# Block attention of a hybrid decoder step: one run of heads over all query blocks, index products and selection rounds shared out among the heads

## The chip, the cores and the metric

The kernel runs on one core of a Trainium2 chip. The metric is the device time of one execution in microseconds; the median of three runs of the kernel before is 3568.92 us (3568.15 to 3571.04). TensorE multiplies matrices, VectorE (DVE), ScalarE (ACT) and GpSimd (POOL) work on tensors, and SyncE (SP) issues the DMA transfers. Each engine works through its own list of instructions in order; semaphores tie the lists together.

## The reference

One step of a one-layer decoder with an RWKV branch, a sparse attention branch, gates and a ConvFFN, over a prompt of 16 + 1024 rows and 8 sequences of 8 new rows. The change touches the prompt's attention and two projections that share its stage. For the prompt rows, in blocks of 128 queries, this is computed:

```python
def indexer_topk(qi, wi, ki_all, q_pos, n_top):        # n_top = 256, 8 index heads of 64
    sc = jnp.einsum('bqhd,bsd->bqhs', qi, ki_all).astype(jnp.float32) * (D_IDX ** -0.5)
    score = jnp.einsum('bqhs,bqh->bqs', jax.nn.relu(sc), wi.astype(jnp.float32))
    score = jnp.where(vis, score, -jnp.inf)            # key position <= query position
    _, idx = lax.top_k(score, n_top)
    return idx, idx <= q_pos[None, :, None]

def sparse_attend(q, k_sel, v_sel, valid):             # 8 heads of 64, 4 key heads
    s = jnp.einsum('bqngd,bqknd->bqngk', qg, k_sel).astype(jnp.float32) * (HD_A ** -0.5)
    p = jax.nn.softmax(jnp.where(valid[:, :, None, None, :], s, -jnp.inf), axis=-1)
    return jnp.einsum('bqngk,bqknd->bqngd', p.astype(v_sel.dtype), v_sel)
```

The projections that share the stage are `rms_norm(x) @ w_in` for the 1792 columns of the RWKV branch, with `p_r + (prev - p_r) * mu` on them, and for the 2048 gate columns, over all 1104 rows.

## The kernel before

`program` runs stages one after the other: norm, attention projections, **`prompt_and_project`** (the stage of the change), sample scores, the RWKV stages, and a tail stage with the FFN. Each stage is one block of the program: no engine begins the next before all have ended this one.

`prompt_and_project` takes the queries in nine blocks j = 0 to 8 (`QB`), with m = 256, 1040, 1024, 896, 768, 640, 512, 384 and 128 keys; block 1 has 16 queries, the others 128. It weaves two jobs.

*Attention.* For each block and each chunk of up to 512 keys TensorE makes a dot product for each of the 8 index heads (L351, into two PSUM banks `PI`; two neighbouring heads lie in the lower and upper 64 rows of the array), ScalarE rectifies it into a ring `RL` of `NR` = 16 buffers (L462), and VectorE weighs it into `SCORE` (`weigh`, L558 and L560). `take` then runs 32 selection rounds for a block with more than 256 keys: MAX8 (L570) finds eight highest scores in a row and MATCH_REPLACE8 (L572) marks them; `choose` makes the mask (L578), or clears it where there are 256 keys or fewer (L581). For each of 8 heads TensorE computes scores (L371, into `PSC`, of which there is one set), VectorE adds the mask and finds the row's peak (`peak_of`, L591 and L595), ScalarE takes the exponential (L473), TensorE transposes (L387), ScalarE copies out (L483, L486) and TensorE multiplies with the values (L402). `normalise` (L603, L607) divides the block's rows, `flip` (L412) turns them, `place` (L499) copies them out and SyncE sends them.

*Projection.* 90 fill units (30 column tiles of 128, in three chunks of 368 rows, eight matmuls each, L338) use the banks `RW` and, where the scores leave it free, the third bank of `PSC`. ScalarE copies a unit out (`evacuate`, L445 to L452); GpSimd mixes each of the first 14 tiles (L527 to L538). SyncE loads the weights in pairs of tiles (`load`) and sends results (`sends`).

The order is written out by hand for each engine. TensorE: for block j first `dot_products(j + 1)` with one unit behind each chunk, `flip(j - 1)`, then `attention(j)`: scores of head 0, and for each head the scores of the next head, transposes with a fill unit between them, and values. Scores of head u + 1 wait until the peak search of head u is done:

```python
                        if u >= 1:
                            pe.wait_ge(peaked, u)
```

VectorE: `weigh(j + 1)`, then for each head of block j `peak_of(j, h)` and `EACH` = 3 rounds of block j + 1 (11 in the last head), then `normalise(j)` and `choose(j + 1)`. ScalarE follows TensorE. Three units are left for the end, and the last block's rows are turned behind them.

Of the kernel before, what the change touches and what calls it, by code (L numbers as in the profile page):

```python
# [21 lines left out]
HD = 64  # L22
# [189 lines left out]
def prompt_and_project(nc, I, T, xT, ya_dram, PM_dram, shift_out, gates, ident):  # L212
# [5 lines left out]
    with ExitStack() as sc:  # L218
# [35 lines left out]
        dots0 = [sum(8 * len(chunks(x)) for _, _, x in QB[:j]) for j in range(NQ + 1)]  # L254
        tiles0 = [sum(8 * len(groups(x)) + 1 for _, _, x in QB[:j]) for j in range(NQ + 1)]

        units = [0] * len(chunks(QB[0][2]))
        for j in range(NQ):
            if j + 1 < NQ:
                units += [0] * len(chunks(QB[j + 1][2]))  # L260
            units += [int(QB[j][2] > 1024)] * 8
        units = (units + [0] * NU)[:NU]
        second, turn = [], 1
# [6 lines left out]
        after_wide = max(u for u in range(NU) if units[u]) + 1  # L270
        bank = lambda u: PSC[:, 1024:1536] if second[u] else RW[:, :]

        with nc.Block() as block:
            @block.sync
            def _(sp):
# [5 lines left out]
                def sends(u):  # L281
                    t, j = u // 3, u % 3
                    if j == 2 and t >= NT:
                        sp.wait_ge(copied, u + 1)
                        sp.dma_start(gates[t - NT], PX[:, t % 2, 0:R]).then_inc(gate_out[t % 2], 16)
                    if j == 2 and t < NT:
                        sp.wait_ge(mixed, t + 1)
                        sp.dma_start(PM_dram[t], PMT[:, t % 2]).then_inc(pm_out[t % 2], 16)
                    if u % 6 == 5 and u // 6 + 2 < NU // 6:
                        load(u // 6 + 2)  # L290
# [11 lines left out]
                u = len(chunks(QB[0][2]))  # L302
                for v in range(u):
                    sends(v)
                for j in range(NQ):
                    n = 8 + (len(chunks(QB[j + 1][2])) if j + 1 < NQ else 0)
                    for v in range(u, min(u + n, NU)):
                        sends(v)
                    u += n
                    if j >= 1:  # L310
                        send_rows(j - 1)
                for v in range(u, NU):
                    sends(v)
                send_rows(NQ - 1)
# [8 lines left out]
            def _(pe):  # L323
                fill = iter(range(NU))

                def half(u, k0):
                    t, j = u // 3, u % 3
                    if k0 == 0:
# [5 lines left out]
                        if second[u] and v < first_wide <= u:  # L334
                            pe.wait_ge(peaked, 8 * WIDE[0] + 8)
# [7 lines left out]
                def dot_products(j):  # L343
                    i, n, m = QB[j]
                    dots = dots0[j]
                    for c, w in chunks(m):
                        for h in range(8):
                            if dots >= 2:
                                pe.wait_ge(rectified, dots - 1)
                            a = HD * (h % 2)  # L350
                            pe.matmul(PI[0:n, dots % 2, 0:w], T["QIT"][a:a + HD, h // 2, 128 * i:128 * i + n],  # L351
                                      T["KIT"][a:a + HD, c:c + w], start=True, stop=True).then_inc(dotted, 1)
                            dots += 1
                        u = next(fill)
                        half(u, 0)
                        half(u, 4)

                def attention(j):
                    i, n, m = QB[j]
                    tiles = tiles0[j]  # L360

                    def scores(h):
                        u, a, kv = 8 * j + h, HD * (h % 2), h // 4
                        if u >= 1:
                            pe.wait_ge(peaked, u)
                        if h == 0 and j in WIDE:
                            v = last_in(first_wide, 1)
                            if v >= 0:
                                pe.wait_ge(copied, v + 1)
                        for c, w in chunks(m):  # L370
                            last = pe.matmul(PSC[0:n, c:c + w], T["QT"][a:a + HD, h // 2, 128 * i:128 * i + n],  # L371
                                             T["KT"][a:a + HD, kv, c:c + w], start=True, stop=True)
                        last.then_inc(scored, 1)

                    scores(0)
                    for h in range(8):
                        u, a, kv = 8 * j + h, HD * (h % 2), h // 4
                        if h < 7:
                            scores(h + 1)
                        f = next(fill, None)  # L380
                        pe.wait_ge(expd, u + 1)
                        for b, (t, k) in enumerate(groups(m)):
                            if tiles:
                                pe.wait_ge(untiled, tiles)
                            for e in range(k):
                                w = min(128, m - 128 * (t + e))
                                last = pe.transpose(PT[0:w, e, 0:n],  # L387
                                                    P[0:n, u % 2, 128 * (t + e):128 * (t + e) + w],
                                                    ident[0:n, 0:n])
                            last.then_inc(tiled, 1)  # L390
                            tiles += 1
                            if f is not None and b < 2:
                                half(f, 4 * b)
                        if f is not None and len(groups(m)) == 1:
                            half(f, 4)
                        pe.wait_ge(untiled, tiles)
                        if h == 0 and j > 0:
                            pe.wait_ge(normed, j)
                        for t in range(-(-m // 128)):
                            w = min(128, m - 128 * t)  # L400
                            v = 128 * kv + a
                            last = pe.matmul(PO[0:n, HD * h:HD * h + HD], PTS[0:w, u % 2, t, 0:n],  # L402
                                             T["V"][0:w, t, v:v + HD], start=t == 0, stop=128 * t + w == m)
                        last.then_inc(summed, 1)

                def flip(j):
                    i, n, m = QB[j]
                    tiles = tiles0[j + 1] - 1
                    pe.wait_ge(normed, j + 1)
                    pe.wait_ge(untiled, tiles)  # L410
# [4 lines left out]
                dot_products(0)  # L415
                for j in range(NQ):
                    if j + 1 < NQ:
                        dot_products(j + 1)
                    if j >= 1:
                        flip(j - 1)  # L420
                    attention(j)
                for u in fill:
                    half(u, 0)
                    half(u, 4)
                flip(NQ - 1)

# [1969 lines left out]
```

## Time and profile before

| | us |
|---|---|
| median of three runs | 3568.92 (3568.15 to 3571.04) |
| the profiled execution | 3569.04 |
| span of its instructions | 3567.2 |
| TensorE busy, whole span | 3063.6 (86%) |
| VectorE busy, whole span | 1734.9 (49%) |
| stage of the change | 300.9 to 1189.7, 888.8 long |

### The profile page before, as it was taken

What the parts mean: (1) busy time and instruction counts of PE and PEld (TensorE: products, weight loads), DVE (VectorE), ACT (ScalarE), POOL (GpSimd) and SP (SyncE); (2) the same over time, 40 slices, a digit from 0 to 9 for tenths busy, and PEclk for the clock granted to TensorE, in tenths of its full rate; (3) what the DMA queues carried; (4) which work ended last, traced back from release to release, by engine and by line L of the source; (5) the groups of instructions that cost most, each with busy time, mean ns of one, the idle gap of its engine ahead of it and who ended that gap; (6) DMA issues with size and microseconds to landing.
All of it is one profiled execution on the core that took longest, in us unless ns stands there. A gap on an engine that the chain in (4) does not pass through costs nothing. (4 is left out here: it accounts for less than half of the span.)

```text
span 3567.2 us, 46676 instructions
## 1 busy us (share of the span) xinstructions
PE 3063.6 (86%) x18288; PEld 1912.8 (54%) x18288; DVE 1734.9 (49%) x2789; ACT 859.5 (24%) x1876; POOL 328.9 (9%) x354
## 2 busy tenths in 40 slices
PE   6887887899899588329996799996989999999998
PEld 4553444565555222129992456663556666556665
DVE  2003888887750155564445699698832221122111
ACT  1112212232222132322221123201223331014420
POOL 0000211220000000000000012200142330000000
PEclk9998888999999789669996899998988988999999
DMA  3001100010111331300000533333354441343332
GB/s 130 10 14 38 43 25 28 32 46 34 46 42 51 116 106 12 102 20 4 4 5 36 171 107 106 112 126 85 130 169 127 140 156 33 109 152 109 106 109 76
DMA packets 87426, 273.67 MB, mean 77 GB/s; under 512 B 22744, under 2 KB 44216, under 8 KB 75312
## 3 DMA queue, kind: packets, MB, share of 16 engines
q1 hardware_dynamic: 75696, 220.23, 18.8%
q0 software_dynamic: 11520, 50.54, 4.4%
q8 instruction: 145, 2.38, 0.3%
q14 instruction: 65, 0.53, 0.0%
HBM read 238.21 MB, written 32.32 MB: 76 GB/s over the span
## 5 line engine op out<-in xcount | busy, mean ns | idle before, releaser
L1717 PE MATMUL tl_P<-tl_XN,tl_WU 128*128 128x368 f32 x2112 | 691.6, 490 | 5.8 <-DVE tl_XN L2063 5.8
L1717 PEld LDWEIGHTS tl_P<-tl_XN,tl_WU 128*128 128x128 f32 x2112 | 414.2, 198 | 266.1 <-issue 32.3
L1729 PE MATMUL tl_P<-tl_HT,tl_WD 128*128 128x368 f32 x1056 | 335.1, 477 | 0.0
L338 PE MATMUL dp_RW<-xT,dp_W 128*128 128x368 f32 x784 | 270.8, 496 | 0.0
L1729 PEld LDWEIGHTS tl_P<-tl_HT,tl_WD 128*128 128x128 f32 x1056 | 202.5, 192 | 126.8 <-issue 3.6
L570 DVE MAX8 dp_top<-dp_SCORE 16x8 f32<-16x1040 f32 (+6 forms) x224 | 211.2, 943 | 68.4 <-issue 68.4
L338 PE MATMUL dp_PSC<-xT,dp_W 128*128 128x368 f32 x656 | 221.8, 489 | 0.0
L572 DVE MATCH_REPLACE8 dp_SCORE<-dp_top,dp_SCORE 16x1040 f32<-16x1040 f32 (+6 forms) x224 | 207.0, 924 | 0.0
L149 PE MATMUL pa_PG<-pa_W,xT 128*128 128x402 f32 (+1 forms) x576 | 203.4, 515 | 1.6 <-PEq L34 1.6
L338 PEld LDWEIGHTS dp_RW<-xT,dp_W 128*128 128x128 f32 x784 | 150.7, 200 | 88.0 <-issue 16.5
L1678 PE MATMUL tl_P<-tl_Z 128*128 128x368 f32 x384 | 128.4, 494 | 48.9 <-DVEq L2034 25.6
L371 PE MATMUL dp_PSC<-KT,QT 64*128 64x512 f32 (+5 forms) x240 | 106.7, 561 | 74.0 <-DVEq L597 74.0
L338 PEld LDWEIGHTS dp_PSC<-xT,dp_W 128*128 128x128 f32 x656 | 125.5, 198 | 74.8 <-issue 13.2
L149 PEld LDWEIGHTS pa_PG<-pa_W,xT 128*128 128x128 f32 (+1 forms) x576 | 110.5, 194 | 90.5 <-issue 20.9
L2010 DVE MAX8 tl_v<-tl_Z 128x8 f32<-128x4100 f32 x32 | 141.8, 4432 | 3.9 <-issue 2.2
L2013 DVE FIND_INDEX8 tl_i<-tl_v,tl_Z 128x8 uint32<-128x4100 f32 x32 | 141.5, 4423 | 0.0
L2000 POOL DMA_INDIRECT tl_Z<-in_cache_kv,tl_PHT x128 | 122.4, 956 | 204.7 <-PE tl_P L1782 168.6
L2016 DVE MATCH_REPLACE8 tl_Z<-tl_v,tl_Z 128x4100 f32<-128x4100 f32 x32 | 141.2, 4414 | 0.0
L1846 ACT ACTIVATE tl_SQ<-tl_X 128x368 f32<-128x368 f32 x48 | 24.5, 509 | 477.9 <-PE tl_P L1662 192.7
L1690 PE MATMUL tl_P<-tl_HT,tl_Z 128*128 128x368 f32 x384 | 126.0, 485 | 12.9 <-issue 12.9
L2052 DVE TENSOR_TENSOR tl_X<-tl_X,tl_P 128x368 f32<-128x368 f32 x24 | 12.9, 538 | 248.6 <-PE tl_P L1729 248.1
L1678 PEld LDWEIGHTS tl_P<-tl_Z 128*128 128x128 f32 x384 | 75.3, 199 | 102.2 <-DVEq L2034 31.1
(337 smaller groups left out, 4173.9 us busy)
## 6 DMA issues: line engine op xcount, KB each, us to landing
tl_WU<-in_wu SPq DMA_DIRECT2D x66, 1024.0 KB, 4.8
tl_WD<-in_wd SPq DMA_DIRECT2D x48, 704.0 KB, 4.0
dp_W<-in_w_rw SPq DMA_DIRECT2D x15, 1024.0 KB, 6.0
tl_Z<-in_wb SPq DMA_DIRECT2D x24, 512.0 KB, 3.8
tl_Z<-in_wo SPq DMA_DIRECT2D x24, 512.0 KB, 3.8
gates<-dp_PX SPq DMA_DIRECT2D x16, 552.0 KB, 2.9
tl_Z<-gates SPq DMA_DIRECT2D x48, 184.0 KB, 3.4
PM_dram<-dp_PMT SPq DMA_DIRECT2D x14, 552.0 KB, 3.0
```

Of the source, the lines that this page charges most:

```text
L149: last = pe.matmul(PG[0:n, c, 0:NC4], xT[:, k, r:r + n], W[:, k, NC4 * c:NC4 * c + NC4], start=k == 0, stop=k == KD - 1)
L338: last = pe.matmul(bank(u)[:, 0:w], W[:, t // 2 % 2, k, 128 * (t % 2):128 * (t % 2) + 128], xT[:, k, c:c + w], start=k == 0, stop=k == KD - 1)
L570: dve.max(top8[0:n, :], SCORE[0:n, 0:m])
L572: dve.match_replace(SCORE[0:n, 0:m], top8[0:n, :], SCORE[0:n, 0:m], TAKEN)
L1678: last = pe.matmul(out[:, 0:W], WM[:, i % 2, o:o + 128], YT[:, j, k, :], start=k == 0, stop=k == 3)
L1690: last = pe.matmul(out[:, 0:W], WM[:, i % 2, 128 * k:128 * k + 128], MT[:, k, :], start=k == 0, stop=k == KD - 1)
L1717: last = pe.matmul(out[:, 0:W], WU[:, i % 2, o:o + 128], XN[:, k, :], start=k == 0, stop=k == KD - 1)
L1729: last = pe.matmul(out[:, 0:W], WD[:, i % 3, 128 * e:128 * e + 128], HT[:, f, :], start=f == 0, stop=f == NF - 1)
L2000: pool.indirect_dma_start(out=KV[:, n % 16, t, :], out_offset=None, in_=I["cache_kv"], in_offset=bass.IndirectOffsetOnAxis(ap=PHT[:, 64 * ...
L2010: dve.max(v8[:, :], SC)
L2013: dve.max_index(i8[:, :], v8[:, :], SC)
L2016: dve.match_replace(SC, v8[:, :], SC, TAKEN)
```

## The change

All of it is in `prompt_and_project`. The 72 heads of the nine blocks become one run on each engine, numbered u = 8j + h.

- TensorE computes scores(u + 1) for every u, over a block's edge too; `flip` of the block before stands in head 1 of the next block.
- Index products are made for blocks with more than 256 keys only (blocks 1 to 7; `pieces`). Those of block 1 stand ahead of the heads with three units. Those of block j + 2 are shared out: in each head of block j one or two of them (`share`), on TensorE behind the next head's scores, on ScalarE behind the exponential, on VectorE behind the peak search.
- `SCORE` has two halves, `NR` is 6 and no longer 16.
- Selection: four rounds in every head (two calls of two) in place of three and eleven. `normalise` of the block before stands in head 0 of the next, between the two calls.
- Fill units: three ahead, two in each of heads 0 to 5, one in each later head, and nine behind the heads. The last `flip` and `place` stand ahead of these nine.
- SyncE loads the next pair of weights ahead of a tile's sends, and sends a block's rows in head 2 of the next.

```diff
-        EACH = 3
-        NR = 16
+        EACH = TOPK // 8 // 8
+        NR = 6
         RL = sb("RL", [128, NR, 512])
-        SCORE, MASK = sb("SCORE", [128, TP]), sb("MASK", [128, TP])
+        SCORE, MASK = sb("SCORE", [128, 2, TP]), sb("MASK", [128, TP])
...
+        NH = 8 * NQ
+        pieces = lambda j: [(c, w, h) for c, w in chunks(QB[j][2]) for h in range(8)] \
+            if j < NQ and QB[j][2] > TOPK else []
+        dots0 = [sum(len(pieces(x)) for x in range(j)) for j in range(NQ + 2)]
+        share = lambda j, h: range(len(pieces(j)) // 8 * h, len(pieces(j)) // 8 * (h + 1))
...
+        AHEAD = len(pieces(1)) // 8
+        fills = lambda u: 2 if u < 6 else 1
+        units = [0] * AHEAD
+        for u in range(NH):
+            units += [int(u + 1 < NH and QB[(u + 1) // 8][2] > 1024)] * fills(u)
...
+                    if u % 6 == 5 and u // 6 + 2 < NU // 6:
+                        load(u // 6 + 2)
...
+                def dot(j, p):
                     i, n, m = QB[j]
-                    dots = dots0[j]
+                    c, w, h = pieces(j)[p]
+                    dots = dots0[j] + p
+                    if dots >= 2:
+                        pe.wait_ge(rectified, dots - 1)
+                    a = HD * (h % 2)
+                    pe.matmul(PI[0:n, dots % 2, 0:w], T["QIT"][a:a + HD, h // 2, 128 * i:128 * i + n],
+                              T["KIT"][a:a + HD, c:c + w], start=True, stop=True).then_inc(dotted, 1)
+
...
+                def scores(u):
+                    j, h = u // 8, u % 8
+                    i, n, m = QB[j]
+                    a, kv = HD * (h % 2), h // 4
+                    if u >= 1:
...
+                for p in range(len(pieces(1))):
+                    dot(1, p)
+                    if p % 8 == 7:
+                        half(p // 8, 0)
+                        half(p // 8, 4)
+                scores(0)
+                for u in range(NH):
+                    j, h = u // 8, u % 8
+                    if u + 1 < NH:
+                        scores(u + 1)
+                    if h == 1 and j:
                         flip(j - 1)
-                    attention(j)
-                for u in fill:
-                    half(u, 0)
-                    half(u, 4)
+                    for p in share(j + 2, h):
+                        dot(j + 2, p)
+                    mine = list(of_head(u))
+                    for f in mine[1:]:
+                        half(f - 1, 0)
+                        half(f - 1, 4)
+                    values(u, mine[-1] if mine else None)
                 flip(NQ - 1)
+                for f in range(min(NU, first_fill[NH]), NU):
+                    half(f, 0)
+                    half(f, 4)
...
+                for p in range(len(pieces(1))):
+                    rectify(1, p)
+                    if p % 8 == 7:
+                        evacuate(p // 8)
+                for u in range(NH):
+                    j, h = u // 8, u % 8
+                    exponential(u)
+                    if h == 1 and j:
                         place(j - 1)
+                    for p in share(j + 2, h):
+                        rectify(j + 2, p)
+                    mine = list(of_head(u))
+                    for f in mine[1:]:
+                        evacuate(f - 1)
+                    untile(u)
+                    if mine:
+                        evacuate(mine[-1])
+                place(NQ - 1)
+                for f in range(min(NU, first_fill[NH]), NU):
                     evacuate(f)
...
+                def weigh(j, p):
                     i, n, m = QB[j]
+                    c, w, h = pieces(j)[p]
+                    dots = dots0[j] + p
+                    dve.wait_ge(rectified, dots + 1)
+                    rl, wi = RL[0:n, dots % NR, 0:w], T["WI"][0:n, i, h:h + 1]
+                    score = SCORE[0:n, j % 2, c:c + w]
+                    if h == 0:
+                        dve.tensor_scalar(score, rl, wi, None, ALU.mult)
...
                 dve.wait_ge(later_in, 16)
-                weigh(0)
-                if QB[0][2] > TOPK:
-                    take(0, TOPK // 8)
                 choose(0)
-                for j in range(NQ):
-                    ahead = j + 1 < NQ and QB[j + 1][2] > TOPK
-                    if j + 1 < NQ:
-                        weigh(j + 1)
-                    for h in range(8):
-                        peak_of(j, h)
-                        if ahead:
-                            take(j + 1, EACH if h < 7 else TOPK // 8 - 7 * EACH)
-                    normalise(j)
-                    if j + 1 < NQ:
+                for p in range(len(pieces(1))):
+                    weigh(1, p)
+                for u in range(NH):
+                    j, h = u // 8, u % 8
+                    chosen_from = j + 1 < NQ and QB[j + 1][2] > TOPK
+                    peak_of(u)
+                    for p in share(j + 2, h):
+                        weigh(j + 2, p)
+                    if chosen_from:
+                        take(j + 1, EACH // 2)
+                    if h == 0 and j:
+                        normalise(j - 1)
+                    if chosen_from:
+                        take(j + 1, EACH // 2)
+                    if h == 7 and j + 1 < NQ:
                         choose(j + 1)
+                normalise(NQ - 1)
 
 
 HALF = (PAST + QS) // 2
```

## Rows read from the trace of the kernel before

**Rows 1.** Stretches: length, busy us (count) of PE, PEld, DVE, ACT, POOL; clock, DMA.
```profile
300.90:318.80 17.90, 12.86 (x32) 6.90 (x32) 4.31 (x10) 2.75 (x9) 0.11 (x2) 0.58 0.35 124
318.80:350.30 31.50, 28.19 (x99) 11.39 (x98) 15.70 (x25) 11.64 (x30) 6.92 (x4) 1.00 0.00 1
350.30:467.30 117.00, 86.84 (x264) 48.19 (x264) 98.97 (x141) 22.67 (x57) 24.29 (x25) 0.85 0.11 38
467.30:593.10 125.80, 100.98 (x458) 53.03 (x458) 108.08 (x142) 28.38 (x74) 32.85 (x28) 0.89 0.11 37
593.10:707.10 114.00, 100.89 (x420) 63.08 (x420) 95.96 (x141) 32.79 (x66) 23.90 (x21) 0.93 0.07 25
707.10:809.40 102.30, 94.74 (x396) 59.87 (x396) 84.02 (x142) 29.91 (x64) 23.40 (x21) 0.95 0.12 40
809.40:900.70 91.30, 82.97 (x340) 52.73 (x340) 71.56 (x133) 25.32 (x50) 0.00 (x0) 0.95 0.09 34
900.70:983.20 82.50, 76.23 (x314) 49.19 (x314) 60.95 (x134) 22.77 (x50) 0.00 (x0) 0.96 0.15 50
983.20:1056.50 73.30, 69.26 (x276) 43.62 (x276) 48.93 (x132) 17.98 (x42) 0.00 (x0) 0.97 0.11 42
1056.50:1117.90 61.40, 58.50 (x220) 36.73 (x220) 7.12 (x28) 13.82 (x33) 0.00 (x0) 0.94 0.20 67
1117.90:1172.90 55.00, 49.56 (x167) 31.08 (x168) 3.63 (x24) 9.89 (x33) 0.00 (x0) 0.94 0.05 21
1172.90:1189.70 16.80, 15.31 (x52) 9.30 (x51) 0.90 (x2) 2.36 (x5) 0.00 (x0) 1.00 0.17 63
```

**Rows 2.** Groups by shape, peak search: busy, mean ns | idle before, released by.
```profile
L591 DVE CUSTOM_DVE_ANT_0 dp_P<-dp_PSC,dp_MASK 128x768 f32<-128x768 f32 x8 | 7.7, 958 | 5.5 <-PE dp_PSC L371 4.7 <-issue 0.9
L591 DVE CUSTOM_DVE_ANT_0 dp_P<-dp_PSC,dp_MASK 128x640 f32<-128x640 f32 x8 | 6.6, 825 | 7.3 <-PE dp_PSC L371 6.4 <-issue 0.9
L591 DVE CUSTOM_DVE_ANT_0 dp_P<-dp_PSC,dp_MASK 128x512 f32<-128x512 f32 x8 | 5.5, 692 | 9.9 <-PE dp_PSC L371 9.4 <-issue 0.5
```

**Rows 3.** Order of time, TensorE: start, length, line [idle before]; lead-in and tail.
```profile
308.46 1.50 PE L351 MATMUL dp_PI<-KIT,QIT 64*128 64x256 f32 x4 [0.20 <-ACT dp_RL L462]
311.58 7.33 PE L338 MATMUL dp_RW<-xT,dp_W 128*128 128x368 f32 x16
330.54 1.04 PE L351 MATMUL dp_PI<-KIT,QIT 64*16 64x512 f32 x4
...
1177.72 5.11 PE L338 MATMUL dp_PSC<-xT,dp_W 128*128 128x368 f32 x16
1182.66 5.11 PE L338 MATMUL dp_RW<-xT,dp_W 128*128 128x368 f32 x16
```

**Rows 4.** Order of time, all engines: scores, rounds, dots, rectifying, weighing.
```profile
351.07 0.70 PE L371 MATMUL dp_PSC<-KT,QT 64*128 64x256 f32 x2 [0.79 <-DVEq L597]
351.19 1.23 DVE L570 MAX8 dp_top<-dp_SCORE 16x8 f32<-16x1040 f32 x1 [0.20 <-issue]
...
425.40 1.13 PE L351 MATMUL dp_PI<-KIT,QIT 64*128 64x512 f32 x4
426.56 1.09 ACT L462 ACTIVATE dp_RL<-dp_PI 128x512 f32<-128x512 f32 x2 [0.90 <-PE dp_PI L351]
...
460.76 5.98 DVE L560 SCALAR_TENSOR_TENSOR dp_SCORE<-dp_RL,WI,dp_SCORE 128x512 f32<-128x512 f32 x7
```

**Rows 5.** Order of time, TensorE: scores after idle times, and a head.
```profile
380.05 0.70 PE L371 MATMUL dp_PSC<-KT,QT 64*128 64x256 f32 x2 [3.10 <-DVEq L597]
...
594.64 3.78 PE L371 MATMUL dp_PSC<-KT,QT 64*128 64x512 f32 x4 [16.87 <-DVEq L597]
...
608.13 1.98 PE L371 MATMUL dp_PSC<-KT,QT 64*128 64x512 f32 x4
617.75 1.98 PE L371 MATMUL dp_PSC<-KT,QT 64*128 64x512 f32 x4
...
810.67 2.93 PE L371 MATMUL dp_PSC<-KT,QT 64*128 64x512 f32 x4 [4.97 <-DVEq L597]
```

More of the change, by code:

```diff
@@ L358, in attention @@
[L358 to L404, printed above, removed]
@@ new lines, in dot @@
+                    c, w, h = pieces(j)[p]
[10 more added lines that the diff above has]
+                    if u >= 1:
+                        pe.wait_ge(peaked, u)
+                    if h == 0 and j in WIDE:
+                        pe.wait_ge(copied, last_in(first_wide, 1) + 1)
+                    for c, w in chunks(m):
+                        last = pe.matmul(PSC[0:n, c:c + w], T["QT"][a:a + HD, h // 2, 128 * i:128 * i + n],
+                                         T["KT"][a:a + HD, kv, c:c + w], start=True, stop=True)
+                    last.then_inc(scored, 1)
@@ L413, in flip, with values @@
                     last.then_inc(tiled, 1)
[L415 to L424 removed]
+                def values(u, fill):
+                    j, h = u // 8, u % 8
+                    i, n, m = QB[j]
+                    a, kv = HD * (h % 2), h // 4
+                    tiles = tile0[u]
+                    pe.wait_ge(expd, u + 1)
+                    for b, (t, k) in enumerate(groups(m)):
+                        if tiles:
+                            pe.wait_ge(untiled, tiles)
+                        for e in range(k):
+                            w = min(128, m - 128 * (t + e))
+                            last = pe.transpose(PT[0:w, e, 0:n], P[0:n, u % 2, 128 * (t + e):128 * (t + e) + w],
+                                                ident[0:n, 0:n])
+                        last.then_inc(tiled, 1)
+                        tiles += 1
+                        if fill is not None and b < 2:
+                            half(fill, 4 * b)
+                    if fill is not None and len(groups(m)) == 1:
+                        half(fill, 4)
+                    pe.wait_ge(untiled, tiles)
+                    if h == 0 and j > 0:
+                        pe.wait_ge(normed, j)
+                    for t in range(-(-m // 128)):
+                        w = min(128, m - 128 * t)
+                        v = 128 * kv + a
+                        last = pe.matmul(PO[0:n, HD * h:HD * h + HD], PTS[0:w, u % 2, t, 0:n],
+                                         T["V"][0:w, t, v:v + HD], start=t == 0, stop=128 * t + w == m)
+                    last.then_inc(summed, 1)
@@ L452, in evacuate, with rectify @@
                     act.drain().then_inc(copied, 1)
[L454 removed]
+                def rectify(j, p):
                     i, n, m = QB[j]
[L456 to L465 removed]
```

160 lines of the change are left out of this document (57 added, 103 removed).

## The prediction, made before the changed kernel had run

> **What bounds the kernel now.** I read the table of stretches first [rows 1]. The block that is changed fills 300.9 to 1189.7 us, 888.8 us of a span of 3567.2, and the next block starts only when all engines have left it, so its length goes into the kernel's time one for one. Its rows are the lead-in, the nine query blocks in the order j = 0 to 8 (each from its first peak search on VectorE to that of the next) and the tail. TensorE is busy 776 of these us, but it is not the limit everywhere. In blocks 0 to 3 VectorE works nearly without a pause: 99.0 us busy in 117.0, and what is left is the gap of 0.2 to 0.35 us behind each drain. There the length is VectorE's own list: eight peak searches, 32 selection rounds for the block ahead, the weighing of the block after it. In blocks 4 to 6 three rounds a head are shorter than TensorE's head, so VectorE waits for scores [rows 2], and then the eleven rounds of the last head and the weighing make TensorE wait. Blocks 7 and 8 and the tail are TensorE's.
>
> **The change, part by part.**
>
> *Products that are dropped.* Blocks 0 and 8 have no more than 256 keys, so their 16 index products go, with their rectifying and weighing. In the lead-in block 1's dots now begin at 300.9 and not at 318.8 [rows 1]. Not all of the 17.9 us comes back: ScalarE starts only when its table has come, so the third pair of dots stays near 308.46 as now (0.3 later, these are wider), two more follow 1.7 apart, and the first projection unit from 312.2 runs at half clock as it does now (7.33 us where a later one takes 5.0) [rows 3]. By this block 1's first chunk with its unit ends at 319.5 where it ended at 330.54 [rows 3]: 11.0 us, and 0.3 more for a wait that the first dots of a chunk keep only once, **-11.3 us**, with the unit that goes with block 0 done elsewhere.
>
> *Blocks 0 to 3.* The same searches, rounds and weighings stand on VectorE in another order, so without a new wait their lengths stay at 117.0, 125.8, 114.0 and 102.3; one normalisation leaves block 0, -1.1. That TensorE has two units in each of the first six heads costs nothing by itself: a head of VectorE is 14.5 us there, TensorE's is two units of 5.0 and about 2.4 of attention products.
>
> *Blocks 4 to 8.* Four rounds in each head in place of three and eleven take away what VectorE waits for scores: -4.7 and -6.4 in blocks 4 and 5 [rows 2]. Block 6 loses that (9.4) and with it block 8's dots and the unit and pause at the edge; by VectorE's list (four rounds of some 1.6 us and a search of 1.1 for eight heads, 1.8 for mask and normalisation) it lasts 62 in place of 73.3: -11.3. Blocks 7 and 8 lose the stop at their edges and the slow unit behind it: about -5.4 and -2.5, from 61.4 less 58.5 busy and 55.0 less 49.6, of which the waits inside each head stay.
>
> *Tail.* 90 units less 3 ahead and 78 in heads leave 9 instead of 3. Nine take 44.6 us, the last normalisation is now waited for ahead of them (1.3), a slow start is 1.2 and the end 0.9: 48.0 against 16.8, +31.2. A unit is 4.95 us from start to start [rows 3]. The sum so far: -11.3 - 1.1 - 4.7 - 6.4 - 11.3 - 5.4 - 2.5 + 31.2 = **-11.5 us**.
>
> *Costed at nothing.* The ring of 6 in place of 16: ScalarE would wait for a weighing three heads back, and in the lead-in a weighing (0.86 us [rows 4]) is as quick as a dot. The weight load moved ahead of the sends on SyncE's queue: a load lands in 6 us and the pair of tiles before it lasts 30; if it were late, TensorE would stand at the first unit of a pair. GpSimd's list is unchanged.
>
> *The new wait.* This decides. VectorE now runs, in head u: search u, then the weighing of the dots of head u, then rounds. TensorE computes these dots behind scores(u+1), and scores(u+1) wait for search u, since there is one set of score banks. So after each search VectorE stands still until scores(u+1), one dot and one rectifying have run in series, and behind the waiting instruction are queued all rounds of the head and the next search, which TensorE's next scores and ScalarE's exponential wait for. Nothing hides it: in each head of blocks 0 to 5 it is added to VectorE's list. Before, the dots of a whole block lay ready in the ring when the weighing began.
> Price of one, at full clock: 0.08 from the end of the search to the scores (these start 0.12 before the rounds, which wait 0.20), 1.91 for scores of 1024 keys, 1.16 from the start of a dot to its rectifying, 0.6 for that, 0.1 to VectorE, less the 0.20 that the rounds wait now [rows 4, 5]: 3.65 us. At half clock the same scores take 3.71 (both are the record's length less 0.07 of overlap) [rows 5] and the dot 0.85 more: 6.3 us. The second dot of a head costs little, as the first pair ran together in 1.13 us [rows 4] and a weighing covers the second rectifying. Scaled by width (0.21 us for 128 keys of scores, 0.32 for 128 columns of dot and rectifying, about double at half clock but for the rectifying), eight heads give, at full and at half clock: block 0 19 and 30; block 1 28 and 48; block 2 27 and 46; block 3 24 and 41; block 4 26 and 44; block 5 22 and 36. Sums: **145 and 246 us**.
>
> *Which clock.* The trace of before shows TensorE at half clock on restart after idle times of 4.97 and 16.87 us, and for some 4 to 8 us from there; after 3.10 us the scores still ran at full clock and the next work did not [rows 5]. In the new blocks 1 to 4 a head lasts 15.7, 14.3, 12.8 and 10.8 us by VectorE's list plus the wait, and TensorE has some 10.5, 10.4, 9.7 and 9.5 us of work in it (9.62 is a head of block 2 today, [rows 5]). Even with the slow part its idle time is 8, 7, 5 and 4 us: it restarts slow in every head, and scores and dot fall into that part. I take the half-clock price for blocks 1 to 4 (179), 27 of 30 in block 0, and 30 of 36 in block 5, whose idle time of 3 us lies at the edge: 236. The turned rows of the block before add 1.1 in one head of each of five blocks (+5), and a dot may start beside the last scores where they use the other half of the rows (-6). Together **+235**, with the -11.5 from above +223.5 us: on the profiled execution's 3569.0 (span 3567.2 and 1.8 around it; the median is 3568.9) that is 3792.5, **3793 us**.
> The Trainium skill ("TensorE: Matmul & The Clock Gate", section "HAM oscillation — how this bites in real kernels") describes this pattern, a wait in each pass of a loop after which the engine starts slow every time, and puts the loss at half of the throttled time. The same page (section on the clock gate) says that the ramp costs under 1% of a usual kernel's span. By that second sentence the slow clock would be worth at most some 36 us here and the time about 3740; the rows on restarts speak for the first.
>
> **The rivals.**
> 1. *TensorE stays at full clock in most heads.* For it: heads of block 0 today with pauses of some 3 us ran fast in part. Against: the restarts after 4.97 and 16.87 us were slow [rows 5]. Then 145 + 3 (turned rows) - 11.5: 3706 us.
> 2. *Faster after all: the weighing finds its input ready.* This would need the dots of head u to be computed before scores(u+1), or the rectifying to be a head ahead. Then only the even spread is left, 3558 us. It decides at a wait of 11.5 us in all, or 0.25 us in each of 48 heads; the full-clock price of the cheapest is 2.4. By the diff's order of the three loops there is no way round it; what is left is that I misread it.
> 3. *The clock never recovers within a head.* TensorE's head at half clock is 21, 21, 19, 19 and 17 us in blocks 1 to 5 and 24.6 in the double heads of block 0, against heads of VectorE of 21.9, 20.5, 18.3, 16.3 and 14: TensorE would bound blocks 3 to 5 and 0, some 97 us more, 3890. Against: in the trace no slow stretch after a restart is longer than about 8 us.
>
> **Chances.** Forecast 0.74 (its own range 3770 to 3815); between it and rival 1, or rival 1, 0.17; rival 3 or other slower results 0.04; rival 2 0.05. The range goes from rival 1's end to the full half-clock sum with something for the edges: 3700 to 3830. A measurement of this kernel tells 0.2% from no change: faster 0.04, same 0.01, slower 0.95.
>
> **What would show it.** In the profile after: in blocks 0 to 5 VectorE idle before the weighing, once a head, put down to the rectifying, 3 to 6 us each, some 230 us in all; TensorE idle before the scores, put down to VectorE's drain; scores of 1024 keys near 3.7 us; a granted clock under 0.85 in these blocks; first peak search near 339.5; nine units in the tail, about 48 us; hardly any wait of VectorE for scores in blocks 4 and 5. The prediction is wrong if the weighing does not wait, or if the scores after the pause run at full clock.

## The result, and the profile after

The changed kernel takes 3765.9 us (median of 4 runs, 3764.1 to 3766.6) beside 3568.5 us of the kernel before: 1.0549 times as long, with an interval of 1.0536 to 1.0562. It is slower by 197 us, and the forecast was 3793 with a range of 3700 to 3830. The profiled execution took 3766.2 us (span 3764.4) against 3569.0. The last projection unit of the block starts at 1379.03 us where it started at 1182.66 [rows 3], 196.4 later. So the whole difference lies in this block.

The table of stretches of the kernel after, blocks 0 to 7 (start and end, length, busy us and count of TensorE, its weight loads, VectorE, ScalarE, GpSimd, then granted clock, DMA share and GB/s):

```profile
341.10:483.60 142.50, 103.66 (x324) 58.90 (x324) 100.67 (x139) 24.59 (x63) 40.02 (x35) 0.86 0.09 35
483.60:655.30 171.70, 117.97 (x426) 55.94 (x426) 104.19 (x141) 26.87 (x71) 23.41 (x21) 0.71 0.07 24
655.30:812.30 157.00, 116.52 (x388) 69.45 (x388) 96.77 (x141) 31.57 (x62) 23.37 (x20) 0.74 0.04 15
812.30:949.20 136.90, 103.17 (x364) 64.42 (x364) 84.01 (x142) 29.55 (x62) 15.90 (x17) 0.79 0.06 22
949.20:1067.00 117.80, 90.12 (x324) 56.33 (x324) 71.58 (x133) 25.34 (x50) 7.81 (x7) 0.81 0.11 35
1067.00:1164.20 97.20, 77.15 (x298) 49.43 (x298) 60.91 (x134) 22.72 (x49) 0.00 (x0) 0.88 0.09 32
1164.20:1226.40 62.20, 60.38 (x232) 37.65 (x233) 46.30 (x125) 15.24 (x32) 0.00 (x0) 0.95 0.13 40
1226.40:1279.10 52.70, 51.81 (x209) 32.94 (x207) 7.06 (x28) 13.26 (x31) 0.00 (x0) 1.00 0.16 48
```

Read it against [rows 1]. Blocks 0 to 5 are longer by 15 to 46 us each. VectorE has the same amount of work in them (block 2: 96.8 us busy, before 96.0), but its pauses have grown from 18 to 60 us in that block. In blocks 1 to 5 TensorE has fewer instructions than before and is still busy longer in each: its granted clock was 0.89 to 0.96 in these blocks and is 0.71 to 0.88 now. Block 6 is shorter by 11 and block 7 by 9.

The waits of blocks 0 to 5 say what VectorE stood for (engine, line, what it waited for: us in total, times, longest):

```profile
PE dp_PSC L367 <- DVEq L599: 209.6, 48, 9.7
DVE dp_SCORE L565 <- ACT dp_RL L464: 165.2, 45, 7.4
DVE dp_top L573 <- issue: 56.6, 188, 0.8
DVE dp_SCORE L563 <- ACT dp_RL L464: 39.8, 10, 6.4
```

The weighing (L563 for the first head of a chunk, L565 for the others) waits for the rectified dots (L464), 205.0 us in all. The waits by block are 25.4, 49.9, 43.7, 35.9, 29.8 and 20.2 us. In blocks 0 to 5 of the kernel before there was no such wait among VectorE's. TensorE's scores (L367) wait for the drain behind the peak search (L599) in all 48 heads. The two waits are the two halves of one ring. One head of block 2, in order of time (start, length, engine, line, what, idle time before it and its releaser):

```profile
676.94 0.15 DVE L597 TENSOR_SCALAR dp_npeak<-dp_peak 128x1 f32<-128x1 f32 x1
...
677.18 3.78 PE L367 MATMUL dp_PSC<-KT,QT 64*128 64x512 f32 x4 [4.92 <-DVEq L599]
...
681.42 2.08 PE L355 MATMUL dp_PI<-KIT,QIT 64*128 64x512 f32 x4
...
683.53 1.08 ACT L464 ACTIVATE dp_RL<-dp_PI 128x512 f32<-128x512 f32 x2 [1.78 <-PE dp_PI L355]
...
684.16 1.62 DVE L565 SCALAR_TENSOR_TENSOR dp_SCORE<-dp_RL,WI,dp_SCORE 128x512 f32<-128x512 f32 x2 [7.07 <-ACT dp_RL L464]
...
685.97 1.09 DVE L573 MAX8 dp_top<-dp_SCORE 128x8 f32<-128x896 f32 x1 [0.19 <-issue]
```

VectorE ends its search at 677.09 and stands for 7.07 us, while TensorE computes the next head's scores, then the dots, and ScalarE rectifies them. TensorE had itself been idle for 4.92 us and does the scores in 3.78 us, where at full clock they take 1.98 [rows 5]: half speed, the chip's 1.2 GHz. Only after the weighing do the four rounds come, which start with the MAX8 at 685.97.

### The profile page after: what moved, and what is told of

It is laid out like the page before. It is cut to its first block and busy times, and to the rows that moved or that the text cites. A ratio compares the mean times of both kernels' runs of the same rounds, so it can differ in the third digit from the quotient of the medians.

```text
span 3764.4 us, 46612 instructions
## 1 busy us (share of the span) xinstructions
PE 3146.1 (84%) x18256; PEld 1949.1 (52%) x18256; DVE 1725.3 (46%) x2773; ACT 856.4 (23%) x1860; POOL 328.6 (9%) x354
## 5 line engine op out<-in xcount | busy, mean ns | idle before, releaser
L367 PE MATMUL dp_PSC<-KT,QT 64*128 64x512 f32 (+5 forms) x240 | 145.4, 738 | 212.6 <-DVEq L599 212.6
L343 PE MATMUL dp_RW<-xT,dp_W 128*128 128x368 f32 x784 | 284.5, 516 | 0.0
L343 PE MATMUL dp_PSC<-xT,dp_W 128*128 128x368 f32 x656 | 238.1, 516 | 0.0
L343 PEld LDWEIGHTS dp_RW<-xT,dp_W 128*128 128x128 f32 x784 | 160.1, 212 | 94.0 <-issue 26.8
L367 PEld LDWEIGHTS dp_PSC<-KT,QT 64*128 64x128 f32 (+1 forms) x240 | 47.1, 222 | 271.6 <-DVEq L599 219.9
L343 PEld LDWEIGHTS dp_PSC<-xT,dp_W 128*128 128x128 f32 x656 | 135.1, 214 | 85.8 <-issue 29.4
L565 DVE SCALAR_TENSOR_TENSOR dp_SCORE<-dp_RL,WI,dp_SCORE 128x512 f32<-128x512 f32 (+5 forms) x91 | 59.7, 656 | 174.1 <-ACT dp_RL L464 169.2
```

Source lines behind the costliest of these rows:

```text
L343: last = pe.matmul(bank(u)[:, 0:w], W[:, t // 2 % 2, k, 128 * (t % 2):128 * (t % 2) + 128], xT[:, k, c:c + w], start=k == 0, stop=k == KD - 1)
```

## The experiments

The lengths of the blocks in us, from one first peak search to the next. The first column is the time of the first peak search of block 0. The forecast has its waits and the 1.1 of the turned rows (blocks 1 to 5) in the blocks, and not its -6:

| | first | 0 | 1 | 2 | 3 | 4 | 5 | 6 | 7 | 8 and tail |
|---|---|---|---|---|---|---|---|---|---|---|
| before | 350.3 | 117.0 | 125.7 | 114.0 | 102.3 | 91.3 | 82.4 | 73.4 | 61.4 | 71.8 |
| forecast | 339.0 | 142.9 | 174.9 | 161.1 | 144.4 | 131.7 | 107.2 | 62.0 | 56.0 | 100.5 |
| after | 341.1 | 142.5 | 171.7 | 157.0 | 136.8 | 117.9 | 97.2 | 62.2 | 52.7 | 107.0 |
| weighing last | 341.4 | 117.8 | 125.0 | 116.3 | 103.2 | 89.0 | 78.3 | 62.1 | 51.5 | 107.0 |
| dots first | 339.9 | 129.0 | 142.9 | 134.1 | 122.2 | 106.0 | 92.2 | 62.2 | 54.5 | |
| more work | 342.1 | 142.1 | 161.3 | 141.4 | 127.9 | 115.2 | 97.8 | 62.1 | 52.5 | |
| same half | 339.9 | 139.9 | 170.9 | 156.6 | 140.4 | 128.3 | 105.3 | 62.1 | 51.5 | |
| even rounds | 350.7 | 125.1 | 133.9 | 122.4 | 115.0 | 92.6 | 82.1 | 70.8 | 60.2 | |

**1. The weighing behind the rounds.** The theory says that the wait exists only because the weighing stands ahead of the rounds. The rounds need nothing that a head's dots give, so they can cover it.

```diff
                     peak_of(u)
-                    for p in share(j + 2, h):
-                        weigh(j + 2, p)
                     if chosen_from:
...
                         take(j + 1, EACH // 2)
+                    for p in share(j + 2, h):
+                        weigh(j + 2, p)
```

> The changed kernel, with the weighing of a head's index products moved on VectorE from directly behind the peak search to behind the four selection rounds; nothing else. My theory: the 208 us or so that the changed kernel lost in blocks 0 to 5 are the serial chain peak search, next scores, dot, rectifying, weighing. Behind the rounds its end (3 to 7 us after the search) lies inside 7 to 12 us of rounds, so VectorE's waits at the weighing fall from 220 us to under 15 and the time goes to 3555 to 3570 us, a little below or at the kernel before. Rival: the loss is in TensorE or in the lists being longer (slow clock from the uneven work, two calls of two rounds, fewer units in blocks 1 to 5): then moving the weighing changes little and the time stays above 3700 us.

It took 3571.7 us, 1.0006 of the kernel before (0.9997 to 1.0015). All entries of VectorE's waits with a total of 2.3 us or more in blocks 0 to 5 (the same view):

```profile
DVE dp_top L573 <- issue: 57.9, 192, 0.9
DVE dp_SCORE L565 <- issue: 10.0, 40, 0.5
DVE dp_P L593 <- issue: 9.8, 43, 0.6
DVE dp_P L593 <- PE dp_PSC L367: 3.8, 1, 3.8
DVE dp_SCORE L563 <- issue: 2.3, 10, 0.2
```

No line names the rectifying any more. What is left before L563 and L565 is the 0.2 to 0.5 us gap behind any instruction that the queue separates. Two lines in another place undo 194 of the 197 us, so the place of the weighing, and with it this wait, is the cause. But the time is not below that of the kernel before either: the -11.5 us that the forecast gave to everything else did not come. It is taken up below.

**2. The dots ahead of the scores.** This takes the scores and the dots out of the chain behind the peak search and leaves the weighing where the change put it.

```diff
                     j, h = u // 8, u % 8
+                    for p in share(j + 2, h):
+                        dot(j + 2, p)
                     if u + 1 < NH:
...
-                    for p in share(j + 2, h):
-                        dot(j + 2, p)
```

> The changed kernel, with the dots of head u on TensorE ahead of the scores of head u + 1 and no longer behind them; ScalarE and VectorE as in the changed kernel. My theory: the scores and the dot leave the chain, and what is left in it is ScalarE's exponential (0.5 to 1.35 us) and one rectifying (0.6), so the wait at the weighing falls to 1.3 to 2.2 us a head, some 85 us in all in place of 220, whatever TensorE's clock is: about 3640 us, between 3620 and 3660. Rival: the wait is for ScalarE, or VectorE's own cost of a switch between rounds and weighing: then it stays above 3720 us.

It took 3669.6 us (1.0274, 1.0258 to 1.0289), 98 more than experiment 1 and 10 above the range that I had expected. VectorE's waits for the rectifying came to 101.1 us, where 205.0 stood:

```profile
DVE dp_SCORE L565 <- ACT dp_RL L464: 82.9, 38, 5.9
DVE dp_SCORE L563 <- ACT dp_RL L464: 18.2, 10, 2.1
```

A head of block 2 in order of time shows what is late now:

```profile
645.10 1.13 PE L355 MATMUL dp_PI<-KIT,QIT 64*128 64x512 f32 x4
...
649.52 1.15 ACT L470 ACTIVATE dp_P<-dp_P,dp_npeak 128x1024 f32<-128x1024 f32 x1 [5.50 <-DVEq L599]
...
650.92 1.09 ACT L464 ACTIVATE dp_RL<-dp_PI 128x512 f32<-128x512 f32 x2 [0.16 <-issue]
651.55 1.62 DVE L565 SCALAR_TENSOR_TENSOR dp_SCORE<-dp_RL,WI,dp_SCORE 128x512 f32<-128x512 f32 x2 [2.09 <-ACT dp_RL L464]
```

The dots lay ready from 646.2, yet ScalarE's queue has the head's exponential ahead of the rectifying, and the exponential waits for the peak. So 2.1 us remain in each head. So the 194 us of experiment 1 split into 96 for the scores and dots in the chain and 98 for what is still in series behind the peak.

**3. More work for TensorE.** Is part of the price the clock? If so, TensorE must come back from its pause at full clock when it has been kept busier. The first half of each head's projection unit is computed again 3, 2 and 2 times in blocks 1, 2 and 3, and the results are overwritten: 138 us more of TensorE's work at full clock.

```diff
+                    for _ in range((0, 3, 2, 2, 0, 0, 0, 0, 0)[j]):
+                        half(fill, 0, True)
                     pe.wait_ge(expd, u + 1)
```

> The changed kernel, with more work for TensorE: in each head of blocks 1, 2 and 3 the first half of the fill unit (four matmuls of 368 columns) is computed three, two and two times more than needed, into the same bank, ahead of the real one; 7.4, 4.9 and 4.9 us a head at full clock, 138 us in all. Outputs do not change. My theory: TensorE has that much idle time in these heads, the pauses shrink from 4 to 7 us to under 3.5, so scores and dots behind a pause run at full clock in most heads and VectorE's wait falls by 1.5 to 2.5 us a head: blocks 1 to 3 together 35 to 50 us shorter, about 3722 us. If it is faster at all, the clock's share of the wait is shown. Rival (the clock is the same or does not matter for the wait): no change, or slower by the part of the added work that does not fit.

It took 3732.8 us (1.0447, 1.0426 to 1.0467): 33 us less than the changed kernel, with 138 us more to do. Blocks 1 to 3 in the table of stretches:

```profile
484.30:645.60 161.30, 151.82 (x618) 82.19 (x618) 108.32 (x142) 27.74 (x71) 24.65 (x21) 0.94 0.07 26
645.60:787.00 141.40, 132.67 (x516) 83.04 (x516) 95.03 (x142) 31.58 (x62) 18.40 (x17) 0.92 0.05 16
787.00:914.90 127.90, 123.30 (x492) 78.52 (x492) 84.35 (x141) 29.38 (x62) 21.27 (x19) 0.95 0.07 24
```

The clock rose from 0.71, 0.74 and 0.79 to 0.94, 0.92 and 0.95, and the waits before the weighing fell in these blocks from 129.5 to 91.5 us. The forecast had 135 us for half clock and 79 for full clock in them. So a price of the slow clock of at least 38 us is shown. It is not all of it, since 0.92 to 0.95 is still not full clock.

**4. Dots in the same half of the rows.** In blocks 4 and 5 the waits were far below the forecast. Each head there has one dot, and even and odd heads use different halves of the 64-row operands. The scores of head u+1 and the dot of head u thus lie in different halves. The edit swaps the order of the index heads in pairs, so that both lie in the same half.

```diff
-        pieces = lambda j: [(c, w, h) for c, w in chunks(QB[j][2]) for h in range(8)] \
+        pieces = lambda j: [(c, w, h) for c, w in chunks(QB[j][2]) for h in (1, 0, 3, 2, 5, 4, 7, 6)] \
...
-                    if h == 0:
+                    if p % 8 == 0:
```

> The changed kernel, with the index heads in the order 1, 0, 3, 2, 5, 4, 7, 6 instead of 0 to 7, so that in blocks 4 and 5 (one dot a head) the dot lies in the same half of the array's rows as the scores ahead of it, and no longer in the other. The same work in all else. My theory on the term that was too large in the forecast (blocks 4 and 5 lost 31 and 21 us where 44 and 30 were put): there the dot ran beside the scores. In the same half it must run behind them, and the wait at the weighing rises from some 3.6 to 5.4 us in block 4 and from 2.3 to 3.9 in block 5: together 20 to 28 us slower, about 3790 us; in blocks 2 and 3 even and odd heads change places and the sum stays. Rival (blocks 4 and 5 were cheaper since their restarts were at full clock): no change, 3766 us.

It took 3788.3 us (1.0610, 1.0594 to 1.0626), 22.5 more than the changed kernel. The four runs spread from 3778.7 to 3792.5, and the profiled one is the shortest, 12.5 us above the changed kernel's. Its stretches of blocks 4 and 5:

```profile
947.70:1076.00 128.30, 105.02 (x324) 62.11 (x324) 71.61 (x133) 25.34 (x50) 7.80 (x7) 0.75 0.09 32
1076.00:1181.30 105.30, 87.62 (x298) 53.73 (x298) 60.94 (x134) 22.72 (x49) 0.00 (x0) 0.82 0.08 27
```

They are 10.4 and 8.1 us longer, and their waits rose by 10.4 and 8.1 (29.8 to 40.2, 20.2 to 28.3). The seventh head of the changed kernel's block 4, in order of time:

```profile
1039.76 1.22 PE L367 MATMUL dp_PSC<-KT,QT 64*128 64x512 f32 x1 [3.19 <-DVEq L599]
...
1039.77 1.22 PE L355 MATMUL dp_PI<-KIT,QIT 64*128 64x512 f32 x1
...
1043.39 0.75 DVE L565 SCALAR_TENSOR_TENSOR dp_SCORE<-dp_RL,WI,dp_SCORE 128x512 f32<-128x512 f32 x1 [3.72 <-ACT dp_RL L464]
```

The same head with both in one half:

```profile
1044.38 2.92 PE L367 MATMUL dp_PSC<-KT,QT 64*128 64x512 f32 x4 [3.10 <-DVEq L599]
...
1047.10 1.91 PE L355 MATMUL dp_PI<-KIT,QIT 64*128 64x512 f32 x2
...
1049.68 0.75 DVE L565 SCALAR_TENSOR_TENSOR dp_SCORE<-dp_RL,WI,dp_SCORE 128x512 f32<-128x512 f32 x1 [5.38 <-ACT dp_RL L464]
```

The pause before the scores is about the same in both, and all the scores of the head last 2.92 us from the first start to the last end in both, the half-clock length. In the first the dot starts 0.01 us behind the scores and runs beside them. In the second it starts 2.72 us behind, and the wait is 1.66 us longer, close to the 1.8 expected. In the second head of each block the turned rows of the block before stand between scores and dot, so there the dot comes late in both kernels (6.31 and 6.72 us of wait in block 4).

**5. Even rounds alone.** This is the kernel before with four rounds in every head in place of three and eleven.

```diff
-        EACH = 3
+        EACH = 4
```

> The kernel before, with one part of the change alone: four selection rounds in every head in place of three and, in the last head, eleven. The forecast booked 4.7, 6.4 and 9.4 us for this in blocks 4 to 6, 20 us. From the run with the weighing behind the rounds, where blocks 4 and 5 are 89.0 and 78.3 us against 91.3 and 82.5, I now expect less: about 2, 4 and 3 us in blocks 4, 5 and 6, 9 us in all, 3561 us (3556 to 3566). Rival (the forecast's own term): 3550 us. Slower than before would mean that TensorE's even heads lose more on restarts than VectorE's waits were worth.

It took 3596.7 us (1.0073, 1.0059 to 1.0087), 25 slower where I had expected some 10 faster. Blocks 0 to 3 are longer by 8.1, 8.2, 8.4 and 12.7 us, blocks 6 and 7 shorter by 2.6 and 1.2, and the last unit of the profiled execution starts 32 us later than before. The edge between blocks 3 and 4, VectorE's instructions in order of time:

```profile
822.80 0.20 DVE L603 RECIPROCAL dp_den<-dp_den 128x8 f32<-128x8 f32 x1 [1.88 <-PE dp_PO L402]
...
835.91 0.29 DVE L558 TENSOR_SCALAR dp_SCORE<-dp_RL,WI 128x128 f32<-128x128 f32 x1 [1.97 <-ACT dp_RL L462]
...
847.09 0.96 DVE L591 CUSTOM_DVE_ANT_0 dp_P<-dp_PSC,dp_MASK 128x768 f32<-128x768 f32 x1 [7.00 <-PE dp_PSC L371]
```

The same edge in the kernel before, in the same view:

```profile
796.20 0.20 DVE L603 RECIPROCAL dp_den<-dp_den 128x8 f32<-128x8 f32 x1 [0.23 <-issue]
...
809.39 0.96 DVE L591 CUSTOM_DVE_ANT_0 dp_P<-dp_PSC,dp_MASK 128x768 f32<-128x768 f32 x1 [0.19 <-issue]
```

Before, the eleven rounds of the last head kept VectorE busy for as long as TensorE needed for that head's values, the next block's dots and its first scores. With four rounds VectorE waits 10.9 us at this edge. What looked like a lump in the schedule was cover. The even spread did pay in blocks 4 to 6 of experiment 1, whose heads run over the edges: there block 6 fell to 62.1 us as forecast, and blocks 4 and 5 lost 2.3 and 4.1.

**6 to 8. A version that gains.** With the weighing last, VectorE bounds blocks 0 to 3 and TensorE has time left there, while nine units stand in the tail and eight in block 8. The edit moves units forward.

```diff
-        fills = lambda u: 2 if u < 6 else 1
+        fills = lambda u: 2 if u < 8 or (u < 16 and u % 2) or u in (17, 19, 21) else 1
```

> The kernel with the weighing behind the rounds, and two fill units in 15 heads in place of 6: heads 0 to 7, every second head of block 1, three heads of block 2; none is left behind the heads. My theory: VectorE bounds blocks 0 to 3 and TensorE has 3 to 5 us of idle time in each head there, so a unit put there costs nothing or 1 us, and the nine units of the tail (44.6 us) go: about 3531 us (3524 to 3542), faster than both kernels. Rival (the idle time is not usable: banks, clock, copies on ScalarE): within 10 us of the run without it, 3562 or more.

It took 3532.1 us (0.9888, 0.9873 to 0.9904), 39.6 less than experiment 1, or 4.4 for each of the nine units that left the tail. In blocks 0 to 3 they were nearly free: 464.0 us together, where experiment 1 has 462.3.

```diff
-        fills = lambda u: 2 if u < 6 else 1
+        fills = lambda u: 2 if u < 24 else 1
```

> The same with two fill units in each of the first 24 heads (blocks 0 to 2), so that the last nine heads have none. In blocks 1 and 2 TensorE's head becomes 15.4 to 16.5 us against VectorE's 15.1 and 13.5, so these blocks get 10 and 15 us longer; the nine heads without a unit lose 4.95 us each but show the chain of scores, search, exponential, transposes and values, some 3.5 us a head, so they gain about 3 each, 27 us. Together about the same as with 15 heads: 3531 us (3520 to 3545). If TensorE's idle time in the early blocks were larger than I read it, 3515 or less.

It took 3498.3 us (0.9792, 0.9777 to 0.9807), the lowest median of this study, 74 us below the kernel before beside which it ran. It was 33 us better than expected. The profiled execution was the longest of four, 3506.8. Its stretches of blocks 0 to 2:

```profile
341.40:464.00 122.60, 105.69 (x357) 62.45 (x356) 104.54 (x140) 25.60 (x67) 48.48 (x41) 0.94 0.13 49
464.00:591.00 127.00, 121.49 (x516) 64.68 (x516) 108.78 (x141) 30.62 (x79) 40.63 (x38) 0.96 0.11 42
591.00:711.30 120.30, 120.02 (x511) 76.36 (x511) 94.71 (x142) 34.43 (x71) 23.74 (x22) 1.00 0.16 56
```

TensorE is now busy for 121.5 of the 127.0 us of block 1 and all through block 2. It has 0.96 and 1.00 of its clock there, where experiment 1 has 0.81 and 0.85, and so takes the units at full speed or nearly so. With eight units more in each, these blocks last 2.1 and 3.9 us longer than in experiment 1; block 0, with two more, lasts 4.7 longer (2.0 in experiment 6, with the same units in it). The heads of block 8 without a unit are short: two of their peak searches in order of time, 2.26 us apart, where a head with a unit took about 6.5.

```profile
1107.90 0.29 DVE L593 CUSTOM_DVE_ANT_0 dp_P<-dp_PSC,dp_MASK 128x128 f32<-128x128 f32 x1 [3.63 <-PE dp_PSC L367]
...
1110.16 0.29 DVE L593 CUSTOM_DVE_ANT_0 dp_P<-dp_PSC,dp_MASK 128x128 f32<-128x128 f32 x1 [1.74 <-PE dp_PSC L367]
```

```diff
-        fills = lambda u: 2 if u < 6 else 1
+        fills = lambda u: 2 if u < 32 else 1
```

> As the run with two fill units in the first 24 heads, now in the first 32 (blocks 0 to 3), so that the last 17 heads have none. That run was 34 us faster than the one with 15 such heads: its heads without a unit in block 8 took 2.3 us in place of 6.5 and blocks 1 and 2 grew by 2 and 4 us only. Here block 3 grows from 105 to some 117 us (TensorE's head is 14.7 us there against VectorE's 12.0 to 12.8) and eight heads of block 7 shrink from 6.9 to some 3.5 us, 27 us in all: about 3483 us (3475 to 3492). If TensorE's work at full clock does not fit beside VectorE's in block 3, it is 3498 or more, and the optimum lies at 24.

It took 3501.0 us (0.9804, 0.9788 to 0.9821): no further gain (the two intervals overlap), and 18 more than expected. Block 3 goes from 105.2 to 117.3 and block 4 from 89.0 to 93.1, and block 7 comes back from 52.6 to 35.9 only. Its heads without a unit last 4.61 us. TensorE's scores there:

```profile
1074.22 1.65 PE L367 MATMUL dp_PSC<-KT,QT 64*128 64x384 f32 x2
...
1078.83 1.65 PE L367 MATMUL dp_PSC<-KT,QT 64*128 64x384 f32 x2
```

1.65 us for 384 keys is half clock; with a unit in each head, as in experiment 7, they take 0.91. The granted clock of block 7 is 0.50 here and 1.00 in experiment 7. So what is taken out of these heads comes back only in part.

## Why the prediction was right, point by point

**The wait** was the step that decided, and it held: a wait in each of the 48 heads, put down to the rectifying, in the chain scores, dots, rectifying. Less the 0.2 us per head that the rounds waited before, they are 195.3 us against the 235 booked. Blocks 0 to 2 came out at 23.8, 48.3 and 42.1 against 27, 48 and 46. **Rival 1** (full clock, 3706) fell by the scores of 3.78 us and by experiment 3. **Rival 2** (the weighing finds its input ready) fell by the 205.0 us of waits before the weighing. **Rival 3** (3890) fell by the lengths of blocks 3 to 5, which were all below the forecast. (The printed prices of the blocks add up to 146 and 245 us, where the forecast has 145 and 246.)

**The term that was mis-sized** is the dot beside the scores, booked at -6. In blocks 3 to 5 the net waits were 34.3, 28.2 and 18.6 where 41, 44 and 30 stood, 34 us less. Experiment 4 brings back 18.5 of them in blocks 4 and 5 of its profile (10.4 and 8.1), and 22.5 by the medians. The forecast put the dots of a block behind all scores as a rule and took the halves for an exception. It did not ask, for each block, which heads' operands lie in the other half. With one dot a head they do in all heads. In blocks 0, 2 and 3 the dot began beside the scores too, in every second head or more; block 3's waits for the first dot of such a head were 4.14, 4.14, 3.83 and 3.82, and 5.81, 5.81, 4.21 and 4.11 with both in one half.

Part of the rest is the clock. In block 5 the forecast booked 30 of the 36 us of half clock (22 at full). There the scores of 640 keys took 1.34 us in four of seven heads, and 2.50 at half clock in experiment 4. In order of time, one head of the changed kernel:

```profile
1141.33 0.69 PE L367 MATMUL dp_PSC<-KT,QT 64*128 64x512 f32 x1 [2.10 <-DVEq L599]
...
1141.86 0.81 PE L367 MATMUL dp_PSC<-KT,QT 64*128 64x512 f32 x3
```

And one of experiment 4:

```profile
1077.17 2.50 PE L367 MATMUL dp_PSC<-KT,QT 64*128 64x512 f32 x4 [4.44 <-DVEq L599]
```

The length of the pause alone does not tell which it will be: after 3.06 us the scores of block 5 took 1.34 (full clock), after 3.19 us those of block 4 took 2.92 (half). How the rest divides between the clock and the halves is not shown by any run.

**Block 0** came out close (23.8 us for 27) partly by luck. The forecast had 3.4 us a head at nearly half clock. The first waits of seven heads were 1.9 to 3.4 us, with scores of 0.70 us (full clock) in three of them, and that of the last head was 6.4, since the next head's scores are already those of block 1, with 1040 keys.

**The -11.5 us** for all the rest did not come. By experiment 1 it is +0.9 by the medians, and the last unit starts 2.0 us later than before. Waits of 195.3 for 235 (-39.7) and a rest of +2.0 for -11.5 (+13.5) make up the 26 us by which the forecast was high. The terms of the rest, measured against forecast:

- *Lead-in*: the first peak search comes at 341.4, not at 339.0. The first dots of 512 columns run at half clock, and in the changed kernel a pair takes 2.36 + 0.20 us where I had taken 1.5 + 0.2 from a pair of 256 columns [rows 3] (TensorE in order of time):

```profile
309.83 2.36 PE L355 MATMUL dp_PI<-KIT,QIT 64*16 64x512 f32 x4 [0.20 <-ACT dp_RL L464]
```

- *Blocks 0 to 3*: 462.3 against 458.0, and 459.0 in the kernel before. "The same list in another order" is not quite free. In these blocks of experiment 1 VectorE is busy 389.5 us where it was 387.0, and stands still 72.9 where it was 72.1. So the gaps of about 0.2 us before the weighings (12.3 us in 50 gaps in blocks 0 to 5) took the place of others. The longer busy time is that of slow weighings: over the usual length of their shape they cost 6.5 us, and 3.9 in the kernel before. The ones read here lie beside GpSimd's work; rows stand under this list.
- *Blocks 4 and 5*: -2.3 and -4.1, not -4.7 and -6.4. Part of what VectorE waited for scores may have turned into these gaps; this is not shown.
- *Block 6*: 62.1 against 62, as forecast.
- *Block 7*: 51.5 against 56. *Block 8 and tail*: 107.0 against 100.5. The two together are 2 us above the forecast. I put the rest down to where the boundary between them was drawn, since TensorE runs one head ahead of the peak searches that mark the blocks.

Experiment 1 in order of time, in block 2:

```profile
653.33 1.92 POOL L532 TENSOR_TENSOR dp_DF<-dp_PX 128x1040 f32<-128x1040 f32 x1 [31.20 <-ACTq L455]
653.88 1.51 DVE L563 TENSOR_SCALAR dp_SCORE<-dp_RL,WI 128x256 f32<-128x256 f32 x1 [0.23 <-issue]
```

The same weighing in the changed kernel, with no GpSimd instruction beside it:

```profile
741.96 0.35 DVE L563 TENSOR_SCALAR dp_SCORE<-dp_RL,WI 128x256 f32<-128x256 f32 x1 [4.36 <-ACT dp_RL L464]
```

It takes 1.51 us beside the GpSimd instruction and 0.35 alone. Not every one is slow there: the weighing at 411.6 us of experiment 1 (128x512) lay beside a GpSimd TENSOR_SCALAR throughout and took 0.49, as elsewhere.

**The clock.** The forecast weighed two sentences of the Trainium skill ("TensorE: Matmul & The Clock Gate"). The rows decide for the one in its section "HAM oscillation — how this bites in real kernels": in block 2 the scores behind the pause take 3.77 or 3.78 us instead of 1.98 in seven of eight heads (the last, of block 3's 896 keys, 3.09). The loss of 1.80 us is 48% of the slow time, near the half that the page gives. The page's other sentence, a ramp below 1% of the span, is not borne out as a bound. Experiment 3 took 38 us of waits off three of six blocks, 1.0% of the span, and the clock was not yet full there. The 3740 that would have followed from that sentence is 26 us short of the time, though 13.5 of these belong to the rest that was put too low.

**Costed at nothing.** The ring of 6, the weight load moved on SyncE's queue and GpSimd's list cost nothing that can be seen: experiment 1 keeps all three, and in its stage one wait names one of them, 0.2 us of ScalarE for a buffer of the ring in the lead-in.

## What to carry to other kernels

An instruction that waits for work started in the same pass of a loop belongs behind all work of its engine that does not need it. The order within an in-order queue was worth 194 us here, and everything else in the change taken together about nothing (+0.9 us). Before evening out a schedule, ask what the lump covers. Before pricing a wait, follow the ring of engines around once and ask at each restart which clock TensorE will have.

## What the runs showed that I had not expected

- Two matmuls of 64 rows that lie in different halves run truly beside each other: scores at 1039.76 and a dot at 1039.77, 1.22 us each, and the head's scores lasted 2.92 us with the dot beside them and without it. Whether operands share a half was worth 22.5 us.
- 138 us more TensorE work made a kernel 33 us faster, since the clock in three blocks rose from about 0.75 to 0.94.
- Eighteen units moved into heads bound by VectorE came cheap (4.7, 2.1 and 3.9 us longer in blocks 0 to 2), while heads emptied of them ran at half clock: 4.61 us a head in block 7 with 384 keys.
- A VectorE weighing beside a GpSimd elementwise instruction took 1.51 us, and the same one 0.35 alone.
